# Expert gates spread over the partitions behind a layer's last block, in front of the combination

## What was changed

The diagonals, the four products and the four copies of the MoE gate move from the mixer's end and the routing to behind the last block (and the branch on extra blocks), in front of layer 0's modulation chunks and of the combination. The diagonals now lie in the buffer of the gathered rows (`xb`), and the products in PSUM banks 0 and 1. Their number and sizes stay as they were.

```
         xb = take(2 * D).rearrange("p (b d) -> p b d", b=2)
+        diag[1] = xb.rearrange("p b n -> p (b n)").rearrange("p (a n) -> p a n", n=512)
...
             def spread_gates(l, s, ns=range(4)):                     # PE
                 for n in ns:
-                    bank = 4 + 2 * s + n % 2
+                    bank = n % 2 if s else 4 + n % 2
...
             def router(l):                                           # PE
...
-                spread_gates(l, 1, (0, 1))
                 pe.wait_ge(*when("mask", l))
...
                 ins.then_inc(*tick("pe", "places", l))
-                spread_gates(l, 1, (2, 3))
...
             def experts(l):                                          # PE
...
                         down(X, i, 0, 0, CAP)
+                spread_gates(l, 1)
                 if l == 0:
                     for m, ln in enumerate(mods_gap + [None]):
...
             def experts(l):                                          # ACT
...
                 fn(small[:, 254:255], small[:, 75:76], ACT.Copy, "y_all", l)
+                gate_rows(l, 1)
                 if l == 0:
                     for m, ln in enumerate(mods_gap):
                         mod_row(*ln, 2 + m % 2, m % 2)
...
-                gate_rows(l, 1)
                 experts(l)
                 chosen(l, 0)
...
                     norm_rows(l, 1, t, j)                            # DVE, residual
-                    if j == 0:
-                        diagonals(l, 1)
...
                         out_copy(X, i, 0, 0, CAP)                    # DVE, experts
+                diagonals(l, 1)
                 if l == 0:
                     for m, ln in enumerate(mods_gap):
                         mod_chunk(*ln, 4 + m % 2)
```

More of the change, by code:

```diff
@@ L1641, in gate_rows @@
                     act.wait_ge(*when("spread", l, s, n))
-                    fn(gatev[:, n // 2, s, 512 * (n % 2):512 * (n % 2) + 512], PB[:, 4 + 2 * s + n % 2, :], ACT.Copy, "gate", l, s, n)
+                    fn(gatev[:, n // 2, s, 512 * (n % 2):512 * (n % 2) + 512], PB[:, n % 2 if s else 4 + n % 2, :], ACT.Copy, "gate", l, s, n)
             def modulated(l, s, tiles=range(TILES)):
```

## The program it belongs to

```
def moe(h, ...):                     # 384 tokens, D = 1024, 16 experts, top 2
    scores = sigmoid(t @ w_router)
    ... the two experts of each token and their weights ...
    out = sum over the two experts of weight * down(silu(t @ gate_e) * (t @ up_e))

for each layer:
    shift, scale, gate = chunks of SiLU(cond) @ w_mod + b_mod        # one row of 1024 per condition
    x = x + gate_mixer * mixer(modulated(norm(x)))
    x = x + gate_moe   * moe(modulated(norm(x)))
```

## The kernel as it stood

| what | before |
|---|---|
| time, median of 3 runs (us) | 1445.62 (1437.51 to 1451.51) |
| profiled execution (us) | 1439.02 |
| its span (us) | 1437.2 |
| PE busy | 1272.3 us (89%) |
| DVE busy | 521.0 us (36%) |
| ACT busy | 334.6 us (23%) |
| mean DMA rate | 238 GB/s |
| chain that ended last | PE 69%, DMA 15%, DVE 7%, issue 6%, ACT 2% |

### Its profile

How to read it: one execution, slowest core, us unless ns; L and a number is a source line. 1 busy time by engine, 2 the same in 40 slices (tenths; PEclk the granted TensorE clock), 3 DMA queues, 4 the chain that set the end, 5 groups by cost and what they waited for, 6 DMA issues and landing times.

```text
span 1437.2 us, 38565 instructions
## 1 busy us (share of the span) xinstructions
PE 1272.3 (89%) x16808; PEld 892.2 (62%) x16808; DVE 521.0 (36%) x1111; ACT 334.6 (23%) x665; POOL 168.0 (12%) x228
## 2 busy tenths in 40 slices
PE   5989999989999898999989749987699899999882
PEld 2448854458888746787777524445464577877651
DVE  1324444135546764311111133446665351111113
ACT  2323221133332213100000032433562221000001
POOL 2004310013434000000000012010000000000001
PEclk8999999999999998999999969999899899999996
DMA  9941148361111127799999975116264379999995
GB/s 391 346 165 62 62 166 271 146 210 51 61 62 62 59 104 305 267 395 391 405 405 414 425 300 182 60 65 234 76 228 176 131 246 385 392 410 404 415 425 176
DMA packets 40230, 342.40 MB, mean 238 GB/s; under 512 B 6474, under 2 KB 11546, under 8 KB 21792
## 3 DMA queue, kind: packets, MB, share of 16 engines
q1 hardware_dynamic: 21888, 302.11, 53.1%
q0 software_dynamic: 7104, 19.57, 4.2%
q10 hardware_dynamic: 11104, 18.75, 4.1%
HBM read 322.30 MB, written 21.45 MB: 239 GB/s over the span
## 4 chain that ended last, share of the span: by engine, by line
PE 69%; DMA 15%; DVE 7%; issue 6%; ACT 2%; ACTq 0%; POOLq 0%; SPq 0%; POOL 0%; DVEq 0%
PE PB L739 64%; DMA arena<-in_w_moe 7%; PE PB L742 5%; DMA ring<-in_w_moe 4%; DVE arena L2091 3%; DMA ring<-in_w_mix 2%; ACT arena L1609 1%; DVE small L2104 1%; DMA ring<-in_w_mod 1%; DMA arena<-expert_out,rows_i 1%; DMA expert_out<-arena 1%; DVE arena L2098 1%; DVE x L2091 1%; DVE arena L2095 0%; DVE arena L2101 0%
## 5 line engine op out<-in xcount | busy, mean ns | idle before, releaser
L739 PE MATMUL PB<-arena 64*64 64x64 f32 (+6 forms) x9476 | 456.6, 290 | 32.0 <-DMA arena<-in_w_moe 12.2
L739 PEld LDWEIGHTS PB<-arena 64*64 64x64 f32 (+3 forms) x9476 | 360.6, 129 | 124.0 <-issue 43.3
L739 PE MATMUL PB<-ring,hT 128*128 128x512 f32 (+1 forms) x720 | 313.5, 591 | 8.4 <-DVE hT L2094 3.6
L739 PEld LDWEIGHTS PB<-ring,hT 128*128 128x128 f32 x720 | 136.8, 193 | 167.6 <-issue 161.6
L739 PE MATMUL PB<-ring,arena 128*32 128x256 f32 (+2 forms) x3520 | 201.7, 385 | 18.3 <-DMA ring<-in_w_moe 18.3
L739 PEld LDWEIGHTS PB<-ring,arena 128*32 128x32 f32 x3520 | 164.2, 111 | 51.5 <-issue 28.0
L1609 ACT ACTIVATE arena<-PB 128x256 f32<-128x256 f32 (+3 forms) x209 | 102.6, 491 | 319.4 <-PE PB L739 272.4
L742 PE MATMUL PB<-cst,arena 128*128 128x128 f32 (+2 forms) x734 | 106.9, 289 | 39.4 <-DVE arena L2091 17.2
L742 PEld LDWEIGHTS PB<-cst,arena 128*128 128x128 f32 (+2 forms) x734 | 84.4, 151 | 76.2 <-issue 41.1
L2512 DVE TENSOR_TENSOR arena<-arena,PB 128x256 f32<-128x256 f32 (+1 forms) x32 | 15.1, 471 | 265.9 <-PE PB L739 148.9
L589 POOL TENSOR_TENSOR arena<-arena,cst 128x256 f32<-128x256 f32 x72 | 49.3, 702 | 263.9 <-DVE arena L2091 245.2
(11 more groups left out here) (152 smaller groups left out, 923.7 us busy)
## 6 DMA issues: line engine op xcount, KB each, us to landing
arena<-in_w_moe SPq DMA_DIRECT2D x50, 2048.0 KB, 21.5
ring<-in_w_moe SPq DMA_DIRECT2D x44, 2048.0 KB, 22.2
ring<-in_w_mod SPq DMA_DIRECT2D x24, 2048.0 KB, 8.5
ring<-in_w_mix SPq DMA_DIRECT2D x22, 2048.0 KB, 8.6
expert_out<-gate ACTq DMA_DIRECT2D x1, 3456.0 KB, 21.7
expert_out<-arena ACTq DMA_DIRECT2D x12, 288.0 KB
tokens<-arena ACTq DMA_DIRECT2D x6, 512.0 KB, 3.3
hT<-in_w_moe SPq DMA_DIRECT2D x2, 1536.0 KB, 8.6
```

The lines of the kernel that those rows point to most:

```text
L739: return nc.tensor.matmul(out, lhsT, rhs, start=start, stop=stop, **k)
```

## On the chip

Change in run time: +0.73%.

| what | before | after |
|---|---|---|
| time, median of 20 runs each (us) | 1442.94 (1434.59 to 1453.12) | 1453.30 (1447.36 to 1458.22) |
| ratio, 95% interval | | 1.0073 (1.0057 to 1.0089) |
| profiled execution (us) | 1439.02 | 1453.0 |
| its span (us) | 1437.2 | 1451.1 |
| PE busy (us) | 1272.3 | 1287.8 |

The kernel became slower by 0.73%, which is 10.5 us of 1442.94 (8.2 to 12.8). The two profiled spans lie 13.9 us apart, 3.4 more than the medians; single executions of one kernel differ by more than that, as the ranges show.

A forecast was written before the change was run, and what follows sets the result against it. The prediction took the expert stage as bound by its weights and little of the removed work as on the path. Its terms, -1.3 + 1.9 + 0.5 = +1.1 us, led to a forecast of 1447 us, with a range of 1438 to 1455 us.

The forecast's parts named there:

- The sum behind them: Whole kernel: -1.3 us for two layers' routing, +1.9 in layer 0's gap, +0.5 in layer 1, together +1.1 us.
- The step that taking the products out of the routing gains 0.65 us a layer: Routing: only PE's products hold something up, around the count and the row pick; removal gains 0.65 us a layer.
- The step that in layer 0's gap ACT's four copies push the modulation back and cost 1.9 us: Layer 0's gap: 2.4 us of gate copies delay the modulation chain, DVE has 0.54 us spare; next layer 1.9 us later.
- The copies' own push: Layer 0's gap, ACT: four gate copies ahead of the modulation rows' copies take 2.4 us and move the chain by that.
- The step that in layer 1 the copy comes 0.5 us late: Behind layer 1's last block: spreading ends near 1421, the copy near 1421.6, so the combination waits some 0.5 us.
- The step that an earlier start of the experts is kept to the end: Expert stage: weight-bound, but places come free from the first block on, so an earlier start is kept; 1.3 us, two layers.
- The strongest way to a slower kernel, about 1453 us: Layer 0's modulation rows wait 6 us on PE for diagonals and slow products; layer 1's last gate copy comes 1.5 us late.

## Afterwards

### Why the prediction was right or wrong

The prediction was 1447 us with a range of 1438 to 1455, and 0.91 for within 1%; the kernel took 1453.3 us, 0.73% more than before (0.57% to 0.89%). The change stayed under 1% and the range held. The sum behind them did not: it said +1.1 us, and 10.5 us (8.2 to 12.8) were measured. That the time still fell into the range is in part luck: the sum stood on a time before of 1445.62 us from three runs, 2.7 above the 1442.94 of twenty, and the range had room for losses that the sum did not have.

Two things made the kernel slower. In the routing, where the tokens are sent to their experts, TensorE's granted clock fell from 1.00 to between 0.72 and 0.74, which cost 2.0 and 2.2 us in the two layers. In layer 0's gap, from the landing of the last block's stores to the combination of the experts' rows, TensorE waited for a PSUM bank, and the combination started 4.6 us later. They explain the loss together: products put back into the routing and a PSUM bank for each of the gate's four products, both edits in one kernel, brought it to 0.9992 of the time before (0.9963 to 1.0021).

- **The step that taking the products out of the routing gains 0.65 us a layer: the wrong sign.** It treated products as time on TensorE and nothing else. In both layers those products stood in TensorE's waits around the count of places, the products that number each expert's tokens, and they kept its clock up. Without them the engine waited 1.3 to 1.8 us on either side of the count, the granted clock of the routing was 0.72 to 0.74 and not 1.00 (a mix of the two levels, 1.2 and 2.4 GHz), and the stretch from the count to the first block's gate products, with which the experts begin, grew from 10.6 to 13.0 us in layer 0 and from 10.6 to 13.2 us in layer 1. The step was right in that the count begins earlier, by 0.3 and 0.4 us after the transposes ahead of it; what is left is 2.0 and 2.2 us. Four products a layer that nobody reads, put back at the old places, brought the clock to 1.00 and the stretches to 10.7 us. The trace of the kernel before could have warned: the transposes just ahead of the gate's products ran at a mean clock of 0.51, the products themselves at 1.00, so the clock had only just risen when the count began. The Trainium skill says on its page "TensorE: Matmul & The Clock Gate", in the part on what is actually happening at the clock gate, that "the default state is throttled, and activity releases the throttle"; the two traces agree with that, 1.00 with the products and 0.72 to 0.74 without.
- **The step that in layer 0's gap ACT's four copies push the modulation back and cost 1.9 us: the right place, but 4.6 us, and by a wait that it did not have.** It counted ACT's copies and overlooked who waits for them. The change puts four products into two banks by turns. Products 2 and 3 wait for the copies of 0 and 1, and ACT makes no copy before the last stores have landed. So TensorE stood still for 3.45 us, and the first rows of layer 1's modulation, done 1.5 us before the landing until then, began 4.3 us behind it. The combination started 13.4 us after the landing instead of 8.8. With four banks, and the same copies in the same order on ACT, it started after 8.7 us. The copies' own push was as predicted: it counted 2.4 us, and with four banks ACT ended the modulation's first two copies 2.5 us later than before. But TensorE gave 2.1 us of it back, since it ran its work behind them at a granted clock of 1.00 where it was 0.68 before. The nearest run without that help is the kernel before with other copies of 4.3 us in the same place: its gap had a mean clock of 0.74 and grew by all of 4.35 us.
- **The step that in layer 1 the copy comes 0.5 us late: it does not come late.** Its own figures, a copy that ends near 1421.6 us and a combination that starts at 1421.50, give 0.1. It carried over the 5.77 us that TensorE needed in layer 0 to come through the branch on extra blocks, and a pace of 0.64 us a product step. In layer 1 TensorE began 3.1 us after its last product and did two of the four products in 1.98 us, 0.5 us a step. The gate was ready 3.6 us before the gathered rows.
- **The step that an earlier start of the experts is kept to the end: right, for a later start.** The experts' stretches took the same in both traces to 0.5 us (244.8 and 244.5 us in layer 0, 242.6 and 242.1 in layer 1), so what the routing lost was not made up behind it.
- **The strongest way to a slower kernel, about 1453 us: its number came, by another way.** It let layer 0's modulation rows wait 6 us for diagonals and products one after another, and layer 1's last copy come 1.5 us late. The rows did wait, but for a bank as well; layer 1 lost nothing at its end; and the routings' loss was no part of it.

The shown parts are 2.0 and 2.2 us in the routings and 4.6 us in the gap, 8.8 us in all, and lie in the interval of the measured 10.5. With four banks alone, so with the routing's loss left, the kernel took 1.0035 of the time before (1.0003 to 1.0067), which is 5.0 us (0.4 to 9.7) for the 4.2 that the routing should cost. The kernel before with nothing but a gap 4.35 us longer took 1.0028 (1.0002 to 1.0054), 4.0 us. With the products alone, so with the gap's loss left, it took 1.0067 (1.0045 to 1.0088), 9.7 us (6.5 to 12.7), where the gap in its trace is 5.1 us longer. This loss is larger than its cause, and what the rest is stays open. The mixer of layer 1 may have a part in it: its granted clock was 0.94 in three executions (222.6 to 223.9 us) and 0.90 to 0.92 in four (226.0 to 229.6 us), of which the changed kernel's trace is one, with 228.3, and that of the products alone another, with 229.6. Whether the change brings that about or chance does is open too; the unchanged kernel's own executions had mean granted clocks from 0.940 to 0.957.

### What to carry to other kernels

Before work is taken off TensorE, look at the granted clock on both sides of it: a few products in a wait can be what keeps the clock up for the critical products behind them, and then the path grows when they are taken away (here the stretch grew by 2.3 and 2.6 us, for products of 3.8 us a layer whose results that path did not need). Where work is moved, follow its whole chain of buffers: two banks by turns tie an engine's second product to whoever empties the first, and here that was an engine that waited for a store to land. A gap in which each engine has idle time is not free as long as one of its queues stands behind a wait that the new work must pass.

### What the runs showed of the hardware

Four products of 512 columns that nobody reads shortened the stretch that they stand in, from 13.0 to 10.7 us and from 13.2 to 10.7 us, at a granted clock of 1.00 instead of 0.72 to 0.74. The clock had risen to 1.00 ahead of the count in the kernel without products too; there it fell to 0.50 before the pick, over 18 small products between waits of 1.3 and 1.4 us. The products are no guarantee: with the products in place nine of ten routings in five traces took 10.6 to 10.7 us, and one took 12.3 us at a clock of 0.86; without them all four in two traces took 13.0 to 13.2 us.
